# A layer norm's scale multiply, moved from GpSimd to VectorE

**Trace summary.** One profiled execution on the slowest core, in us unless ns is written; L12 is line 12 of the kernel. 1 busy time (PEld: TensorE's weight loads), 2 busy tenths in 40 slices (PEclk: granted clock), 3 DMA queues, 4 the chain that ended last, 5 costly groups with the idle time before them and its releaser, 6 DMA issues.

```text
span 1255.0 us, 12693 instructions
## 1 busy us (share of the span) xinstructions
PE 1019.9 (81%) x5108; PEld 480.1 (38%) x5108; DVE 265.3 (21%) x644; ACT 166.4 (13%) x345; POOL 53.2 (4%) x57
## 2 busy tenths in 40 slices
PE   8999968777786877777999986867777878787796
PEld 7865423323141413232488561413232323233232
DVE  2637110101010101102534450101011010101056
ACT  2233100110010101000214220001000100110011
POOL 1002000000000000000310010000000000000012
PEclk9998989898888989889999988889889889898898
DMA  9913399999999999999943128999999999999940
GB/s 358 413 69 135 156 428 428 429 428 427 430 428 428 428 430 428 428 428 402 338 167 137 68 91 337 428 427 428 429 429 428 427 429 429 428 428 430 424 153 33
DMA packets 45764, 438.87 MB, mean 350 GB/s; under 512 B 3874, under 2 KB 5410, under 8 KB 21154
## 3 DMA queue, kind: packets, MB, share of 16 engines
q1 hardware_dynamic: 44770, 437.32, 83.4%
q10 hardware_dynamic: 576, 1.05, 0.2%
q0 software_dynamic: 384, 0.05, 0.0%
HBM read 437.35 MB, written 1.05 MB: 349 GB/s over the span
## 4 chain that ended last, share of the span: by engine, by line
DMA 49%; PE 43%; DVE 4%; SPq 2%; issue 1%; ACT 0%; POOL 0%; DVEq 0%
DMA ring<-in_w_gate 19%; DMA ring<-in_w_down 15%; DMA ring<-in_w_up 14%; PE bank L955 11%; PE bank L755 6%; PE bank L990 6%; PE bank L944 5%; PE bank L763 5%; PE bank L876 3%; SPq L302 2%; PE bank L1025 1%; PE bank L735 1%; PE bank L850 1%; PE bank L745 1%; PE bank L867 1%
## 5 line engine op out<-in xcount | busy, mean ns | idle before, releaser
L955 PE MATMUL bank<-ring,scratch 128*32 128x512 f32 x2048 | 306.9, 668 | 85.1 <-DMA ring<-in_w_up 54.9
L990 PE MATMUL bank<-ring,scratch 128*32 128x512 f32 x1024 | 179.7, 733 | 77.5 <-DMA ring<-in_w_down 77.5
L955 PEld LDWEIGHTS bank<-ring,scratch 128*32 128x32 f32 x2048 | 71.1, 119 | 281.4 <-issue 160.0
L944 PE MATMUL bank<-scratch,h 128*128 128x128 f32 x512 | 130.1, 409 | 20.1 <-DVE acc L683 20.1
L944 PEld LDWEIGHTS bank<-scratch,h 128*128 128x128 f32 x512 | 124.5, 334 | 49.5 <-DVE acc L683 31.7
L990 PEld LDWEIGHTS bank<-ring,scratch 128*32 128x32 f32 x1024 | 39.9, 131 | 215.0 <-issue 107.6
L683 DVE TENSOR_TENSOR acc<-acc,bank 128x512 f32<-128x512 f32 x64 | 42.0, 678 | 323.6 <-PE bank L1003 323.6
L755 PE MATMUL bank<-hT,ring 128*128 128x256 f32 (+2 forms) x464 | 83.0, 336 | 0.3 <-DMA ring<-in_w_in_a 0.3
L380 POOL TENSOR_TENSOR h<-h,lnp 128x512 f32<-128x512 f32 x24 | 29.9, 1265 | 1156.3 <-ACT h L390 1156.3
L755 PEld LDWEIGHTS bank<-hT,ring 128*128 128x128 f32 (+1 forms) x464 | 72.6, 189 | 9.6 <-issue 2.0
L670 DVE TENSOR_TENSOR scratch<-bank,scratch 128x512 f32<-128x512 f32 x16 | 11.1, 692 | 303.4 <-ACT scratch L478 303.4
(11 more groups left out here) (130 smaller groups left out, 559.1 us busy)
## 6 DMA issues: line engine op xcount, KB each, us to landing
ring<-in_w_gate SPq DMA_DIRECT2D x64, 2048.0 KB, 22.1
ring<-in_w_up SPq DMA_DIRECT2D x64, 2048.0 KB, 20.9
ring<-in_w_down SPq DMA_DIRECT2D x64, 2048.0 KB, 16.1
ring<-in_w_ple_gate SPq DMA_DIRECT2D x4, 2048.0 KB, 20.3
ring<-in_w_in_a SPq DMA_DIRECT2D x3, 2048.0 KB, 14.5
ring<-in_w_o_a SPq DMA_DIRECT2D x2, 2048.0 KB, 20.5
ring<-in_w_q_b SPq DMA_DIRECT2D x2, 2048.0 KB, 18.1
ring<-in_w_o_b SPq DMA_DIRECT2D x2, 2048.0 KB, 20.4
```

What stands on the lines that cost most here:

```text
L944: ins = mm(gather_bank(c)[:, i * P:(i + 1) * P], part[:, b, 2 * c + i, :], pick[:, b].rearrange("p e s -> p (e s)"), start=(b == 0), stop= ...
L955: ins = mm(o[lane, :], xgT[:, k, lane], expert_slot(chunk + e)[:, k, :], start=(k == 0), stop=(k == GATE_ROWS - 1))
L990: ins = mm(bank[4 + half_][lane, :], midT[:, k, lane], expert_slot(c + e)[:, k, half_ * 512:(half_ + 1) * 512], start=(k == 0), stop=(k == ...
```

**Old kernel.**

| what | value |
|---|---|
| time, median of 3 runs | 1257.45 us (1257.29 to 1257.74) |
| the profiled execution's own time | 1256.8 us |
| its span | 1255.0 us |
| TensorE busy (matmul) | 1019.9 us, 81% |
| VectorE busy | 265.3 us, 21% |
| ScalarE busy | 166.4 us, 13% |
| GpSimd busy | 53.2 us, 4% |
| the 24 scale multiplies of GpSimd, L380 | 29.9 us, 1265 ns each |
| chain that ended last | DMA 49%, PE 43%, DVE 4% |
| data moved | 438.87 MB, mean 350 GB/s |
| router matmuls L914 of the first row block, layer 0 | 1.98 us (16 matmuls, from 107.52 us) |
| granted TensorE clock, 112 to 114 us | 1.00 |
| granted TensorE clock, 116 to 120 us | 0.50 |

**Reference program.**

```python
def layer_norm(x, g, b):
    mu = jnp.mean(x, axis=-1, keepdims=True)
    var = jnp.mean(jnp.square(x - mu), axis=-1, keepdims=True)
    return (x - mu) * lax.rsqrt(var + LN_EPS) * g + b

for i in range(2):
    h = layer_norm(ALPHA * h + attention_i(h), ln_g[i, 0], ln_b[i, 0])
    h = layer_norm(ALPHA * h + hier_moe(h), ln_g[i, 1], ln_b[i, 1])   # 32 experts, 2 per token
    ple = (p[i] @ w_ple[i]) * jax.nn.sigmoid(h @ w_ple_gate[i])
    h = layer_norm(ALPHA * h + ple, ln_g[i, 2], ln_b[i, 2])
```

**Modification.** GpSimd's multiply is gone, and its semaphore `gained` with it. VectorE waits for `centered` instead, multiplies the centred half row by deviation and scale in one operation, waits for that to be written (`link`), and adds the shift in a second operation.

```diff
@@ gpsimd
-                pool.wait_ge(lnp_ready, 2 * n + 1)
-                for m in range(4):
-                    b, j = divmod(m, 2)
-                    c = slice(j * 512, (j + 1) * 512)
-                    pool.wait_ge(centered, 4 * n + m + 1)
-                    nc.gpsimd.tensor_tensor(h[:, b, c], h[:, b, c], lnp[:, 0, c], ALU.mult).then_inc(gained, 1)
@@ vector, layer_norm
                 for j in range(2):
                     c = slice(j * 512, (j + 1) * 512)
-                    dve.wait_ge(gained, 4 * n + 2 * b + j + 1)
-                    V.scalar_tensor_tensor(h[:, b, c], h[:, b, c], dev, lnp[:, 1, c], ALU.mult, ALU.add).then_inc(h_ready, 1)
+                    dve.wait_ge(centered, 4 * n + 2 * b + j + 1)
+                    link(V.scalar_tensor_tensor(h[:, b, c], h[:, b, c], dev, lnp[:, 0, c], ALU.mult, ALU.mult))
+                    V.tensor_tensor(h[:, b, c], h[:, b, c], lnp[:, 1, c], ALU.add).then_inc(h_ready, 1)
```

More of the change, by code:

```diff
@@ L160, in trunk @@
         dense_used = sem("dense_used")
-        mean_ready, centered, gained, h_ready = sem("mean_ready"), sem("centered"), sem("gained"), sem("h_ready")
+        mean_ready, centered, h_ready = sem("mean_ready"), sem("centered"), sem("h_ready")
         turned = sem("turned")
```

**After the run.** The edit hardly moved the run time (+0.21%).

The changed kernel takes 1259.69 us (median of 11 runs, 1256.92 to 1262.33). The kernel before, timed beside it, takes 1257.29 us (11 runs, 1255.33 to 1258.88). The ratio is 1.0021, with a 95% interval of 1.0012 to 1.0030: 0.2% slower, where 8 us less was forecast.

The account below looks back on a forecast made before the run. The norms before router and expert stage were taken to lie on the path that sets the end, through the expert weight transfers. Gains of 6.4, 1.0, 0.4 and 0.5 us, together 8.3 us, gave 1249.0 us, range 1243.5 to 1254.0 us.

Parts of the forecast that it names:

- Together 8.3 us: Sum over the norms: 6.4 us before the two expert stages, 1.0 us between layers, 0.4 us behind last experts, 0.5 us at the end.
- The price of the multiplies: In one norm row block, GpSimd's two multiplies draw out two small VectorE steps; about 2.0 us lost, which the change returns.
- The price of the added operations: Two more VectorE operations per norm block on 128x512 tiles; with issue gaps 1.45 us come back.
- The layer's gain: Before each layer's router and expert stage: about 5 us or 1.8 us by TensorE's clock, mean 3.2 us, twice 6.4 us.
- its lower case: TensorE's clock still falls after the idle before the router; a layer gains about 1.8 us.
- 1.7 us of idle: TensorE's idle of 3.01 us before the router's transposes shrinks to about 1.7 us, its first half block coming 1.8 us earlier.
- The small terms: Norm between the layers about 1.0 us, norm behind the last experts 0.4 us, very end 0.5 us.
- The feared way to slower: Long small steps aren't GpSimd's doing and stay; seven path blocks pay 1.45 us each, ending at 1267.5 us; slower 0.03.

**Why the prediction was wrong.**

**The main cause.** The change made every norm on the path cheaper and the start of the kernel 7.4 us later. Taking the multiplies away left the broadcast, which copies the norms' rows to all partitions, as the last thing that GpSimd does in an execution. The next execution needs other code for its first iota, an instruction that fills a table, and waits 8.9 us for it; the identity matrix, the first transposes (4.25 us before, 11.68 us after) and all that follows wait with it. Shown by: one small iota added as GpSimd's last instruction, which puts the switch back where nothing waits for it, and the same changed kernel took 1249.48 us instead of 1259.69 us, with the first iota at 1.08 us instead of 9.74 us. And by the other direction: the old kernel with the new form in its last norm only took 1263.47 us against 1257.11 us, with the first iota at 11.02 us. With the new form in the first five norms and the multiplies in the last, the first iota was back at 1.09 us and the kernel took 1251.80 us.

**The step that failed** is the one that summed the effects of the change over the norms alone ("Together 8.3 us") and took them off the time before. It counted what GpSimd's multiplies cost while they run and left out what they leave behind. The start of the kernel had no term; it came to 7.4 us of delay. The profile before held the warning: GpSimd sat idle for 9.14 us with no visible cause ahead of its first broadcast, while its first iota ran at 1.09 us, at once: the one needed a switch, the other did not. With the early start brought back by the iota at GpSimd's end, the changed kernel took 7.6 us less than the kernel before, with an interval of 4.9 to 9.8 us: the sum over the norms, 8.3 us, lies inside it.

**The price of the multiplies was right.** The prediction said that two of VectorE's small steps are drawn out to 1.20 and 1.18 us because GpSimd multiplies at that moment, and that this goes away. In the changed kernel all 72 of these steps take 0.16 or 0.22 us, and a block ends 0.54 us earlier, against 0.55 us forecast. With the multiplies left in the last norm only, steps of that norm alone are drawn out, to as much as 1.20 us. The Trainium skill, "SBUF — State Buffer", section "SBUF: two separate sides", says that VectorE and GpSimd share a pair of ports that one of them holds for a whole instruction while the other waits, where the VectorE instruction has two inputs in SBUF and GpSimd's reads SBUF, or where VectorE's runs in a 2-port mode. The trace agrees: each drawn-out step, with two such inputs, is about as long as one multiply (1.27 us).

**The price of the added operations was right.** 0.75 and 0.69 us each, four in a row from 118.76 to 121.62 us, 2.86 us where two took 1.41 us: 1.45 us, as forecast.

**The layer's gain was near its lower case.** The prediction left open whether TensorE's clock stays up behind the shorter idle (5 us a layer) or falls (1.8 us), and took 3.2 us as the mean of the two, which is 3.4 us. In layer 0 it fell all the same, but only when the transposes were done and part of the router's matmuls (2.90 us instead of 3.63 us); in layer 1 it fell too (granted clock 0.50 from 734 to 740 us). It had reckoned with 1.7 us of idle; there were 1.38 us and 0.73 us. The gain was 2.35 us in layer 0 and 2.4 us in layer 1. The term was 0.8 us too large, twice.

**The small terms held.** Between the layers, where VectorE no longer waits for GpSimd, 1.2 us against 1.0 us forecast; behind the last experts and at the very end together 0.9 us against 0.9 us. Altogether the profile of the changed kernel regains 6.8 us at the norms (2.35 + 1.15 + 2.4 + 0.9) and that of the changed kernel with the iota last 6.6 us, against 8.3 us.

**The feared way to slower did not happen.** It was that the small steps stay long and each block on the path pays 1.45 us. The steps became short; the loss came from a part of the kernel that the diff doesn't touch.

**What stays open.** By the medians the changed kernel loses 2.4 us, while its profile says 0.1 us; the changed kernel's runs lie further apart (5.4 us) than those of before (3.6 us), and the profile is of the fastest. Where the slower ones lose the rest is not shown. The clock may be part of it: the three runs with the highest mean granted clock (0.919) took 1256.92 to 1259.44 us, the four with the lowest (0.907 to 0.910) 1259.69 to 1262.33 us. That the wait is a matter of the execution before is inferred, as no trace spans two executions. But GpSimd's last instruction decides it in all five kernels: where it is a broadcast the first iota starts at 9.74 and 11.02 us, where it is a multiply or an iota at 1.08 to 1.09 us. Why the switch is longer at the start than in the course of the kernel is open.

**What to carry to other kernels.**

Here GpSimd started each profiled execution with the code on which the kernel ends. Before an engine's last instruction is moved, removed or added, ask what it leaves loaded and what the first instruction needs; a switch that must be paid is best paid at the end, under other work. Look at idle time that the profile ends with "issue" (a wait for nothing that it shows) on an engine before a change of its kind of work: the 9.14 us ahead of GpSimd's first broadcast stand in no list of instructions. And GpSimd's operations drew out VectorE's even where these had one element per partition, so an engine that is busy for 4% of the time can still set the length of a chain on another.

**What the runs showed of the hardware.**

The idle that a switch of GpSimd's code left was 5.90 to 6.52 us between multiply and broadcast in the course of the kernel before, 7.56 us ahead of the iota added at the end, 9.14 us ahead of the first broadcast of the kernel before, and 10.58 us ahead of the late first iota of the kernel with the new form in the last norm alone.

A broadcast on GpSimd also draws out VectorE's small operations. In the kernel before, the one behind the first norm started 3.8 us after that norm, for the switch came first. In the changed kernel it starts at once, at 121.72 us, and meets the router (VectorE's timeline):

```profile
122.03 0.86 DVE L623 SCALAR_TENSOR_TENSOR gpen<-lg,route,rev 128x4 f32<-128x4 f32 x1
122.93 0.16 DVE L624 TENSOR_REDUCE route<-gpen 128x1 f32<-128x4 f32 x1
123.12 1.08 DVE L625 TENSOR_SCALAR gpen<-gpen,route 128x4 f32<-128x4 f32 x1
```

One block later the same two lines take 0.21 and 0.23 us. The 1.5 us cost nothing here, since TensorE's filler matmuls end at 131.27 us and the router's last step on VectorE at 129.84 us.
